# Convolution taps on TensorE, earlier roots and sums at two norms, and the last V products added straight to the stream

## The chip, the cores and the metric

The kernel runs on one core of a Trainium2 chip. The metric is the device time of one execution in microseconds (us); lower is better. The engines are named as the profile names them: PE (TensorE matmul), PEld (TensorE weight load), DVE (VectorE), ACT (ScalarE), POOL (GpSimd) and SP (SyncE, which here issues most DMAs).

## What is computed

One inference step of a two-layer encoder over 512 prompt tokens and 32 sample tokens (544 columns in all), width 1024. Each layer has a mixing block and a feed-forward block that looks up experts (PEER); each block is entered through an RMS norm with shift and scale, and left through a gate onto the stream `x`:

```python
h = rmsnorm(x, norm_mix_g[l]) * (1 + sc1) + sh1
if l % 2 == 0:      # layer 0
    a = a_lin * jax.nn.sigmoid(a_gate)
    a_conv = depthwise_causal_conv(ext_a, dw_a) + db_a        # 31 taps, 512 channels
    a_out = jax.nn.silu(layernorm(a_conv, ln_g, ln_b))
    ...             # b_out: pooled windows and a small product per group
    y = jnp.concatenate([a_out, b_out], axis=-1) @ w_out
...
x = x + g1 * y
h = rmsnorm(x, norm_ffn_g[l]) * (1 + sc2) + sh2
x = x + g2 * peer(h, ...)
...
return rmsnorm(x, final_g), ...
```

Six vectors per layer (`sh1` to `g2`) come from one more product, `silu(c) @ w_ada[l] + b_ada[l]`. `peer` is computed densely: all 16384 experts' products with U, a gate for each, and the product with V.

## The kernel before

Features lie on the 128 partitions and tokens on the free axis: X is 8 chunks of 128 features by 544 tokens. For norms and residuals the tokens are taken in two halves of 272 columns (`h` = 0 and 1) and the chunks in pairs (`i` = 0 to 3). Large products run in f16 with both operands split in a high and a low part, three passes each; ACT makes the high part of a weight slot (`high`, L1003) and DVE the low part (`low`, L1389), each for 4096 columns at a time. A PE output goes to one of the places of PSUM in turn; PE waits for the reader of a place before it writes it again. Each engine runs its own list in the order in which it is written, and waits on semaphores; no planner reorders anything.

The stretches that the change touches:

- **Mixing of layer 0.** PE computes 12 chunks of the input projection, and between them, and after them, the rows of the adaLN product (`ada_rows`, L680, 24 row groups, each with a 2 MB weight slot that SP loads once the buffer's former rows are done, L439). Meanwhile DVE computes the depthwise convolution with one instruction per tap and chunk (`conv_tap`, L1527 and L1531, 31 taps x 4 chunks, 574 columns), two chunks interleaved and the second of a pair 7 taps behind (`SOLO`). In between DVE makes the pooled windows (`pool_windows`, L1501), PE multiplies them (`pool_branch`, L699), ACT and DVE take the result (`take_pool`, L1051; L1553), and DVE splits a weight slot (`low(0, 1.0)`). When all four chunks are ready PE sums them over the channels with a matrix of ones (`column_sums`, L648), DVE centers, ACT squares, PE sums again, and DVE and ACT finish the layer norm and the activation (to L1579). The output projection is L618; its part over the pooled half runs ahead of the part over the convolution.
- **Feed-forward norms (norms 0 and 2).** After the output projection DVE adds each pair to X (`residual_pair`, L1380), ACT squares it (`square_pair`, L978), DVE adds the squares (L1626), PE sums them over the partitions (`half_sums`, L660), DVE scales (L1353), ACT takes the reciprocal root (`half_roots`, L984), and DVE refines it in four short instructions (L1355 to L1358), multiplies (L1365), ACT shifts and scales (L994), and DVE splits in two f16 parts (L1370, L1372). The first query weights are consumed as four PE pairs in the order (0,0), (1,0), (0,1), (1,1) (`first_slot`, `first_pair`, L711), with the sums of the second half between the first pair and the second.
- **End of the V phase (norms 1 and 3).** The last V group comes out in pairs (`last_v_group`, L834). DVE adds each pair to the accumulator (`add_pair`, L1821) and then the accumulator, times the gate, to X (`experts`, L1829); ACT squares X, and the norm follows as above. In the second layer the final norm and the output (`final`, L1837) end the program.

ACT must load a table before it uses a function that the loaded one lacks (`ACT_TABLE_LOAD` rows).

Of the kernel before, what the change touches and what calls it, by code (L numbers as in the profile page):

```python
# [33 lines left out]
P = 128  # L34
D = 1024
KD = D // P
# [35 lines left out]
SOLO = 7  # L72
WARM = 18
# [164 lines left out]
FIRST_USES = POOL_AT + KA  # L238
# [32 lines left out]
def build(nc, xT, vectors, state_a, state_b, state_c, w_pool, keys, whole_w, split_w, U, V,  # L271
          out_y, out_ap, out_as, out_bp, out_bs, out_cp, out_cs, gates_dram, act_dram, x_dram):
    with ExitStack() as ctx:
# [23 lines left out]
        arena = sb("arena", [P, 18176])  # L297

# [12 lines left out]
        def vecs(name):  # L311
# [19 lines left out]
                  H[:, :, :].rearrange("p k t -> p (k t)")[:, 0:SLOT], ring[:, 1, :], ring[:, 0, :]]  # L331

# [59 lines left out]
        x_ready, sq_ready, std_ready, xn_ready, h_ready = (sem(x) for x in "x_ready sq_ready std_ready xn_ready h_ready".split())  # L392
# [14 lines left out]
        squares_added = sem("squares_added")  # L407
        g_in, w_ready, acc_zero = sem("g_in"), sem("w_ready"), sem("acc_zero")
# [175 lines left out]
        def _(pe):  # L584
# [109 lines left out]
            def pool_branch(g):  # L694

                u = begin("dve")
# [5 lines left out]
            def first_pair(norm, i, h, of):  # L702
# [12 lines left out]
            def first_slot(norm, of):  # L715

                split_ready(0)
                for i, h in ((0, 0), (1, 0), (0, 1), (1, 1)):
                    first_pair(norm, i, h, lambda ph, k: of(h, ph, k))
                    if (i, h) == (0, 0):  # L720
                        half_sums(norm, 1, begin("dve"))
# [127 lines left out]
            for l in range(LAYERS):  # L849
                if l == 0:  # L850
# [31 lines left out]
                    for s in range(EARLY + 2 * len(BETWEEN), 20):  # L882
                        ada_rows(s)
# [13 lines left out]
                    column_sums(u_sum, CONV, range(KA), KA, conv_ready, 1, EA_PAD).then_inc(mm_done, 1)  # L897
# [3 lines left out]
                    pe.wait_ge(dve_read, 1 + KA)  # L901
# [56 lines left out]
        def _(act):  # L958
# [26 lines left out]

            def modulate_half(norm, h):

                half_roots(norm, h)
# [69 lines left out]
            for l in range(LAYERS):  # L1058
# [30 lines left out]
                if l == 0:  # L1089
# [4 lines left out]
                    for n, c in enumerate(BETWEEN):  # L1094
# [10 lines left out]
                    for g in range(KA):  # L1105
# [16 lines left out]
                    for k in range(KA):  # L1122
                        z_part(k, k + 1)
                    act.wait_ge(mod_ready, 3)
                else:
# [11 lines left out]
                    take_in_pair(0, 0)  # L1137
                    modulate_half(1, 1)
# [36 lines left out]
                high(1, U_SCALE)  # L1175
# [13 lines left out]

                take_pair(0, 0)  # L1190
                modulate_half(2 * l, 1)
                take_pair(1, 0)
# [72 lines left out]
                if not last:  # L1265
                    high(0, U_SCALE)
                w.take("dve", 5)
                for n, (i, h) in enumerate(((0, 0), (1, 0), (2, 0), (3, 0), (0, 1))):
                    act.wait_ge(x_ready, 8 * l + n + 1)
                    square_pair(i, h)  # L1270
                if last:
                    half_roots(3, 0)
                else:
                    modulate_half(1, 0)
                w.take("dve", 3)
                for i in range(1, 4):
                    act.wait_ge(x_ready, 8 * l + 4 + i + 1)
# [5 lines left out]
        def _(pool):  # L1283
# [24 lines left out]
            for l in range(LAYERS):  # L1308
                if l:
                    pool.wait_ge(x_ready, 1)  # L1310
# [8 lines left out]
        def _(dve):  # L1319
# [30 lines left out]
            def half_inverse_root(norm, h):  # L1350

                t, u = COLS[h], next_use()
                dve.tensor_scalar(stat[:, 0, t], ps_halves(u)[:, 0, :], 1.0 / D, EPS, ALU.mult, ALU.add).then_inc(dve_read, 1)  # L1353
                dve.wait_ge(half_root, 2 * norm + h + 1)
# [5 lines left out]
            def half_norm(norm, h, dst):  # L1360

                half_inverse_root(norm, h)
# [11 lines left out]
            def residual_pair(l, i, h):  # L1374

                v = ps_halves(next_use())
                for c in range(2):
                    k = 2 * i + c
                    for a, b, s in HALF_SEG[h]:
                        ins = dve.scalar_tensor_tensor(out=X[:, k, a:b], in0=v[:, c, a - h * HALF:b - h * HALF],  # L1380
                                                       scalar=mod[:, l, mod_at["g1"] * KD + k, s:s + 1],
# [47 lines left out]
            for l in range(LAYERS):  # L1429
# [54 lines left out]
                if l == 0:  # L1484
# [35 lines left out]
                    def conv_tap(c, i):  # L1520

                        if i == 0:
                            glu(c)
                            dve.wait_ge(glu_ready, c + 1)
                        tap = vecs("dw_a")[:, c * WA + i:c * WA + i + 1]
                        if i == 0:
                            ins = dve.tensor_scalar(CONV[:, c, :], EA[:, c, 0:wide], tap, vecs("db_a")[:, c:c + 1],  # L1527
# [5 lines left out]
                        if i < WA - 1:  # L1533
# [6 lines left out]
                    for n in range(2 * WA + SOLO):  # L1540
                        if n < 2 * WA:
                            conv_tap(2 * (n // WA), n % WA)
                        if n >= SOLO:
                            conv_tap(2 * ((n - SOLO) // WA) + 1, (n - SOLO) % WA)
# [4 lines left out]
                        if n in (54, 58):  # L1549
                            for g in range(KA - 1) if n == 54 else (KA - 1,):  # L1550
                                dve.wait_ge(z_high, g + 1)
# [404 lines left out]
```

## Time and profile before

| | before |
|---|---|
| median of 3 runs (lowest, highest) | 3646.64 us (3645.7, 3646.81) |
| profiled execution: time, span | 3645.32 us, 3643.5 us |
| PE busy; PEld busy | 3587.6 us (98%); 3010.3 us (83%) |
| DVE busy; ACT busy | 2617.2 us (72%); 1014.0 us (28%) |
| chain that ended last, by engine | PE 90%, DVE 7%, DMA 2%, ACT 1% |
| mean granted TensorE clock | 0.994 |

The span runs from the first instruction to the last; the profiled execution's own time is 1.82 us longer than its span and 1.32 us under the median. Times in the rows below count from the start of the span. A row of the timeline is a start, a duration, the engine, the source line, the operation, the tiles and shapes, and the count of instructions that were merged; the bracket gives the idle time before it and what released it.

### The profile page before, as it was taken

Reading aid. Unit: us, or ns where it says so; the run is one execution under the profiler, and the core shown is the slowest. Engines: PE = TensorE matmul, PEld = TensorE weight load, DVE = VectorE, ACT = ScalarE, POOL = GpSimd, SP = SyncE. Lnnn points to the kernel's source line nnn. Section 1 sums busy time; section 2 is a strip of 40 time slices with the busy share of each in tenths; the row PEclk is TensorE's granted clock in tenths of the full one; section 3 lists DMA queues with packets and bytes.
Section 4 is the critical chain, followed back from the end, with each engine's and each line's share of the span. In section 5 each row is a group of like instructions: output and inputs, shape, how many; then the busy total and the mean of one; then the engine's idle time right before and its main releaser. Section 6 shows DMA issues by size and latency. Waiting matters only on the chain.

```text
span 3643.5 us, 72966 instructions
## 1 busy us (share of the span) xinstructions
PE 3587.6 (98%) x31812; PEld 3010.3 (83%) x31812; DVE 2617.2 (72%) x4106; ACT 1014.0 (28%) x929; POOL 11.9 (0%) x34
## 2 busy tenths in 40 slices
PE   8899999999999999999999999999999999999998
PEld 5478888888888888888888888888888888888887
DVE  5979555566666888888865885565666488888887
ACT  3143334334331111111132432333333311111111
POOL 0000000000000000000000000000000000000000
PEclk9899999999999999999999999999999999999999
DMA  9821436364567444455323224454564765445551
GB/s 377 348 106 71 164 143 207 148 221 166 186 221 300 193 190 190 190 193 200 141 93 105 95 97 158 166 204 165 186 219 160 264 252 198 190 191 196 199 196 37
DMA packets 201130, 667.25 MB, mean 183 GB/s; under 512 B 11984, under 2 KB 157536, under 8 KB 157664
## 3 DMA queue, kind: packets, MB, share of 16 engines
q1 hardware_dynamic: 195504, 663.68, 49.1%
q8 instruction: 165, 2.70, 0.3%
q10 hardware_dynamic: 5392, 0.56, 0.1%
q14 instruction: 37, 0.30, 0.0%
q0 software_dynamic: 32, 0.01, 0.0%
HBM read 514.72 MB, written 149.49 MB: 182 GB/s over the span
## 4 chain that ended last, share of the span: by engine, by line
PE 90%; DVE 7%; DMA 2%; ACT 1%; issue 0%; SPq 0%; DVEq 0%; ACTq 0%
PE PS L771 38%; PE PS L815 38%; PE PS L630 4%; PE PS L801 3%; PE PS L737 2%; DVE arena L1531 2%; PE PS L618 2%; PE PS L711 1%; DVE ring L1389 1%; DMA ring<-whole_w 1%; PE PS L834 1%; ACT ring L1003 1%; DVE H L1365 0%; DMA arena<-gates_dram 0%; PE PS L750 0%
## 5 line engine op out<-in xcount | busy, mean ns | idle before, releaser
L771 PE MATMUL PS<-X,ring 128*128 128x272 f16 x12288 | 1437.0, 279 | 2.4 <-ACT arena L1188 2.4
L771 PEld LDWEIGHTS PS<-X,ring 128*128 128x128 f16 x12288 | 1198.9, 98 | 221.1 <-issue 2.9
L815 PE MATMUL PS<-arena,ring 128*128 128x272 f16 x11904 | 1379.2, 279 | 2.2 <-ACT H L1214 1.1
L815 PEld LDWEIGHTS PS<-arena,ring 128*128 128x128 f16 x11904 | 1164.6, 98 | 216.8 <-issue 2.7
L1389 DVE SCALAR_TENSOR_TENSOR ring<-ring 128x4096 f16<-128x4096 f32 x148 | 654.7, 4424 | 540.6 <-ACT ring L1003 532.1
L1003 ACT ACTIVATE ring<-ring 128x4096 f16<-128x4096 f32 x148 | 535.1, 3615 | 1174.2 <-PE PS L815 1137.5
L1801 DVE TENSOR_TENSOR ACC<-PS,ACC 128x544 f32<-128x544 f32 x496 | 351.5, 719 | 204.6 <-PE PS L815 204.6
L1214 ACT ACTIVATE H<-PS 128x544 f32<-128x544 f32 x256 | 159.9, 625 | 975.7 <-PE PS L771 975.7
L1791 DVE TENSOR_TENSOR arena<-arena 128x544 f32<-128x544 f32 x256 | 292.3, 1142 | 44.7 <-DMA arena<-act_dram 44.7
L1795 DVE TENSOR_TENSOR arena<-arena 128x544 f16<-128x544 f32 x256 | 185.8, 726 | 8.7
L737 PE MATMUL PS<-X,ring 128*128 128x272 f16 x1152 | 137.4, 279 | 3.9 <-DVE ring L1389 3.9
L1236 ACT COPY ACC<-PS 128x1024 f32<-128x1024 f32 x136 | 131.5, 1016 | 24.0 <-PE PS L801 24.0
L801 PE MATMUL PS<-arena 128*128 128x128 f16 x2176 | 136.4, 218 | 0.0
L737 PEld LDWEIGHTS PS<-X,ring 128*128 128x128 f16 x1152 | 112.6, 98 | 24.4 <-DVE ring L1389 4.3
L801 PEld LDWEIGHTS PS<-arena 128*128 128x128 f16 x2176 | 130.5, 97 | 2.6
L1744 DVE TENSOR_TENSOR arena<-pairs,arena 128x2048 f16<-128x2048 f16 x68 | 83.1, 1223 | 67.4 <-PE PS L801 67.1
L1793 DVE CAST arena<-arena 128x544 f16<-128x544 f32 x256 | 113.7, 444 | 8.8
L630 PE MATMUL PS<-arena,ring 128*128 128x272 f16 x960 | 111.4, 279 | 0.0
L630 PEld LDWEIGHTS PS<-arena,ring 128*128 128x128 f16 x960 | 93.9, 98 | 17.4
L618 PE MATMUL PS<-ACC,ring 128*128 128x272 f16 x768 | 89.6, 279 | 0.0
L1531 DVE SCALAR_TENSOR_TENSOR arena<-arena,vec 128x574 f32<-128x574 f32 x120 | 89.2, 811 | 0.5
L618 PEld LDWEIGHTS PS<-ACC,ring 128*128 128x128 f16 x768 | 75.2, 98 | 14.0
(177 smaller groups left out, 1780.6 us busy)
## 6 DMA issues: line engine op xcount, KB each, us to landing
ring<-U SPq DMA_DIRECT2D x64, 2048.0 KB, 10.6
ring<-V SPq DMA_DIRECT2D x64, 2048.0 KB, 7.8
act_dram<-H SPq DMA_DIRECT2D x64, 1088.0 KB, 5.0
gates_dram<-ACC SPq DMA_DIRECT2D x68, 1024.0 KB, 5.4
arena<-gates_dram SPq DMA_DIRECT2D x32, 2176.0 KB, 9.5
arena<-act_dram SPq DMA_DIRECT2D x64, 1088.0 KB, 5.0
ring<-split_w SPq DMA_DIRECT2D x17, 2048.0 KB, 8.1
arena<-whole_w SPq DMA_DIRECT2D x11, 2048.0 KB, 11.9
```

What stands on the lines that cost most here:

```text
L618: mm = pe.matmul(ps_halves(u)[:, c, :], parts[i // 2][:, pw, at:at + P], Z16[:, ph, k, COLS[h]], start=(start and n == 0 and k == ks[0]), ...
L630: mm = pe.matmul(ps_halves(u)[:, half, :], parts[lane][:, pw, k * 512 + m * P:k * 512 + (m + 1) * P], HM[l][:, ph, k, COLS[half]], start=( ...
L737: mm = pe.matmul(ps_halves(u)[:, half, :], parts[lane][:, pw, k * 512 + c % 4 * P:k * 512 + (c % 4 + 1) * P], H16[:, k, half, ph, :], star ...
L771: mm = pe.matmul(ps_halves(u)[:, half, :], parts[lane][:, pu, k * 512 + j * P:k * 512 + (j + 1) * P], H16[:, k, half, ph, :], start=(k == ...
L801: mm = pe.matmul(ps(u, 1024)[:, i * P:(i + 1) * P], E2[:, buf, b, :, e], G1[:, buf, n, b, :, e], start=(n == 0), stop=(n == 1))
L815: mm = pe.matmul(ps_halves(u)[:, half, :], parts[lane][:, pv, j * D + c * P:j * D + (c + 1) * P], WT[:, grp, pw, j, half * HALF:(half + 1) ...
L1003: act.activation(parts[lane][:, 0, :], raw[lane], ACT.Copy, scale=scale).then_inc(high_made[lane], 1)
L1389: dve.scalar_tensor_tensor(out=parts[lane][:, 1, :], in0=raw[lane], scalar=scale, in1=parts[lane][:, 0, :], op0=ALU.mult, op1=ALU.subtract ...
L1531: ins = dve.scalar_tensor_tensor(out=CONV[:, c, :], in0=EA[:, c, i:i + wide], scalar=tap, in1=CONV[:, c, :], op0=ALU.mult, op1=ALU.add)
L1791: dve.tensor_tensor(a, a, gate, ALU.mult).then_inc(wf_ready, 1)
L1795: dve.tensor_tensor(WT[:, grp, 1, j, :], a, WT[:, grp, 0, j, :], ALU.subtract).then_inc(w_ready, 1)
L1801: dve.tensor_tensor(acc, ps_halves(u), acc, ALU.add).then_inc(dve_read, 1)
```

## The change

Three edits.

1. Sixteen of the 31 taps of convolution chunk 3 move from DVE to PE (`TAPS_PE = 16`). ACT builds sixteen 128x128 diagonal matrices (the identity scaled by a tap), PE multiplies them with the shifted input in f32 and accumulates in one PSUM place (`conv_taps`), split in 8, 3 and 5 taps between the adaLN rows, and DVE adds the sum to its own 15 taps (`join`). The chunks are summed in the order 0, 1, 3, 2. The pooled windows come four steps earlier in DVE's list, and the four pool products are split in two and two.
2. At the feed-forward norms `half_roots` comes ahead of the square of the next half, or of the first query pair; a root of a spare column loads the table ahead (`load_root`); the sums of the second half are issued inside the first query pair, ahead of its last two chunks; `high(1)` moves behind the modulation of the second half.
3. At the end of V the accumulator goes onto X ahead of the last products (`experts`, now per chunk), and the last products go from PSUM, times the gate, onto X (`last_pair`), without the accumulator; two chunks of the second half are done while ACT takes the root (`second_chunks`).

```diff
+TAPS_PE = 16
-FIRST_USES = POOL_AT + KA
+FIRST_USES = POOL_AT + KA + 1
...
+            def conv_taps(u, first, last):
+
+                for i in range(first, last):
+                    for a, b, s in SEG:
+                        o = s * EA_PAD + i
+                        mm = pe.matmul(ps(u)[:, a:b], taps[i], EA[:, KA - 1, a + o:b + o],
+                                       start=(i == 0), stop=(i == TAPS_PE - 1))
+                return mm
...
                 for k in range(KD):
+                    if sums is not None and k == KD - 2:
+                        half_sums(norm, 1, sums)
...
-                    for s in range(EARLY + 2 * len(BETWEEN), 20):
-                        ada_rows(s)
+                    ada_rows(18)
+                    p0, p1, u_conv = (begin("dve") for _ in range(3))
+                    pe.wait_ge(taps_made, TAPS_PE)
+                    pe.wait_ge(glu_ready, KA)
+                    conv_taps(u_conv, 0, 8)
+                    ada_rows(19)
+                    conv_taps(u_conv, 8, 11)
                     ada_rows(20)
                     ada_turn(5)
                     pe.wait_ge(pool_in, 16)
                     pe.wait_ge(pooled, 1)
-                    for g in range(KA - 1):
-                        pool_branch(g)
+                    pool_branch(0, p0)
+                    pool_branch(1, p1)
                     ada_rows(21)
-                    pool_branch(KA - 1)
+                    conv_taps(u_conv, 11, TAPS_PE).then_inc(mm_done, 1)
+                    pool_branch(2, begin("dve"))
+                    pool_branch(3, begin("dve"))
                     ada_rows(22)
                     ada_rows(23)
                     ada_turn(6)
...
+            def load_root():
+
+                act.activation(spare[:, :], ones[:, 0:1], ACT.Abs_reciprocal_sqrt)
...
+                        if c in (6, 7):
+                            for i in range(8 * (c - 6), 8 * (c - 6) + 8):
+                                at = (KA - 1) * WA + i
+                                act.activation(taps[i], ident[:, :], ACT.Identity,
+                                               scale=vecs("dw_a")[:, at:at + 1]).then_inc(taps_made, 1)
...
-                for n, (i, h) in enumerate(((0, 0), (1, 0), (2, 0), (3, 0), (0, 1))):
-                    act.wait_ge(dve_read, first + n)
-                    square_pair(i, h)
+                for i in range(4):
+                    act.wait_ge(dve_read, first + i)
+                    square_pair(i, 0)
+                half_roots(2 * l, 0)
+                square_pair(0, 1)
                 modulate_half(2 * l, 0)
...
-                high(1, U_SCALE)
                 act.wait_ge(state_out, (64, 96)[l])
...
+                half_roots(2 * l, 1)
                 take_pair(0, 0)
                 modulate_half(2 * l, 1)
+                high(1, U_SCALE)
                 take_pair(1, 0)
...
+                    def join():
+
+                        u = next_use()
+                        dve.wait_ge(dve_step, done[KA - 1])
+                        for a, b, s in SEG:
+                            at = CONV[:, KA - 1, a + s * EA_PAD:b + s * EA_PAD]
+                            ins = dve.tensor_tensor(at, ps(u)[:, a:b], at, ALU.add)
+                        ins.then_inc(dve_read, 1)
...
+                    short = WA - TAPS_PE
+                    for n in range(2 * WA):
...
+                        if SOLO <= n < SOLO + WA:
+                            conv_tap(1, n - SOLO)
+                        elif SOLO + WA <= n < SOLO + WA + short:
+                            conv_tap(3, n - SOLO - short, TAPS_PE)
                         if n == 12:
                             low(0, U_SCALE)
-                        if n == 50:
+                        if n == 46:
                             pool_windows()
...
+                        if n == 54:
+                            pool_low(0)
+                            pool_low(1)
                         if n == 56:
                             low(0, 1.0)
+                        if n == 58:
+                            join()
+                            pool_low(2)
+                        if n == 60:
+                            pool_low(3)
...
+                def last_pair(i, h):
+
+                    dve.wait_ge(experts_begun, max(begun[2 * i, h], begun[2 * i + 1, h]))
+                    residual_pair(l, i, h, "g2")
...
+                for k in range(2):
+                    experts(k, 0)
+                last_pair(0, 0)
+                for k in range(2, 6):
+                    experts(k, 0)
+                last_pair(1, 0)
                 if not last:
                     low(0, U_SCALE)
...
                 if last:
-                    half_inverse_root(3, 0)
+                    half_inverse_root(3, 0, second_chunks)
                 else:
-                    half_norm(1, 0, lambda s, k: HM[1][:, s, k, COLS[0]])
...
+                    half_norm(1, 0, lambda s, k: HM[1][:, s, k, COLS[0]], second_chunks)
+                for k in range(4, 6):
+                    experts(k, 1)
+                last_pair(1, 1)
+                for k in range(6, KD):
+                    experts(k, 1)
+                last_pair(2, 1)
                 if last:
-                    final(range(3), 0)
-                experts(3, 1, add_pair(3, 1))
+                    final(range(2), 0)
+                last_pair(3, 1)
```

## Rows read from the trace of the kernel before

**Rows 1.** The chain that ended last, in order of time (start, duration, piece).
```profile
124.44 17.45 DVE arena L1531 x24
...
190.88 27.81 PE PS L618 x240
```

**Rows 2.** Timeline of DVE's taps, two chunks interleaved.
```profile
127.26 14.63 DVE L1531 SCALAR_TENSOR_TENSOR arena<-arena,vec 128x574 f32<-128x574 f32 x20
```

**Rows 3.** Timeline of PE beside the convolution: rows, pool products, column sums.
```profile
134.42 1.92 PE L680 MATMUL PS<-H,keyT 128*32 128x512 f32 x16
...
144.09 3.59 PE L680 MATMUL PS<-arena,keyT 128*32 128x512 f32 x16 [7.75 <-DMA arena<-whole_w]
...
151.97 3.40 PE L699 MATMUL PS<-arena,wpool 128*128 128x512 f32 x12
...
165.83 3.64 PE L680 MATMUL PS<-arena,keyT 128*32 128x512 f32 x16 [3.39 <-DMA arena<-whole_w]
...
171.97 6.49 PE L648 MATMUL PS<-arena,ones 128*128 128x512 f32 x12
...
180.98 1.74 PE L648 MATMUL PS<-arena,ones 128*128 128x512 f32 x4 [2.53 <-DVE arena L1531]
```

**Rows 4.** Timeline of weight loads in the first column sums (two chunks in turn).
```profile
16.75 0.41 PEld L648 LDWEIGHTS PS<-H,ones 128*128 128x128 f32 x3 [0.24 <-issue]
...
17.83 0.41 PEld L648 LDWEIGHTS PS<-H,ones 128*128 128x128 f32 x3 [0.24 <-issue]
```

**Rows 5.** Stretches: busy us of PE, PEld, DVE, ACT, POOL; granted clock; DMA share.
```profile
140.00:145.00 5.00, 0.91 (x8) 0.26 (x12) 4.97 (x5) 0.00 (x0) 0.00 (x0) 0.57 1.03 442
...
150.00:155.00 5.00, 5.00 (x30) 2.73 (x23) 4.96 (x10) 3.44 (x4) 0.00 (x0) 1.00 0.98 419
...
170.00:175.00 5.00, 4.73 (x13) 3.31 (x14) 4.97 (x7) 2.98 (x3) 0.00 (x0) 0.50 0.82 319
```

**Rows 6.** Timeline of ACT in the middle of the projection chunks.
```profile
96.00 0.62 ACT L1038 ACTIVATE arena<-PS 128x544 f32<-128x544 f32 x1 [9.05 <-PE PS L630]
```

**Rows 7.** Timeline of the layer norm behind the column sums.
```profile
185.82 4.42 DVE L1389 SCALAR_TENSOR_TENSOR ring<-ring 128x4096 f16<-128x4096 f32 x1
...
190.92 0.72 DVE L1343 TENSOR_SCALAR stat<-PS 128x544 f32<-128x544 f32 x1 [0.68 <-PE PS L648]
...
200.70 2.63 DVE L1579 TENSOR_TENSOR ACC<-arena,ACC 128x544 f16<-128x544 f32 x4
```

**Rows 8.** Timeline of the feed-forward norm of layer 0.
```profile
220.59 1.28 ACT L984 ACT_TABLE_LOAD   x1
...
222.34 0.44 DVE L1355 TENSOR_TENSOR stat<-stat 128x272 f32<-128x272 f32 x1 [2.12 <-ACT stat L984]
...
237.99 5.73 PE L711 MATMUL PS<-X,ring 128*128 128x272 f16 x48 [1.71 <-DVE ring L1389]
...
244.75 0.44 DVE L1353 TENSOR_SCALAR stat<-PS 128x272 f32<-128x272 f32 x1 [2.40 <-PE PS L660]
...
251.40 11.28 PE L711 MATMUL PS<-X,ring 128*128 128x272 f16 x96 [1.20 <-DVE X L1372]
```

**Rows 9.** Timeline of the same norm in layer 1.
```profile
2026.49 5.73 PE L711 MATMUL PS<-X,ring 128*128 128x272 f16 x48 [0.29 <-DVE ring L1389]
```

**Rows 10.** Timeline behind the V phase of layer 0.
```profile
1828.58 3.83 PE L660 MATMUL PS<-H,ones 128*128 128x272 f32 x16
...
1849.85 0.66 ACT L978 ACTIVATE H<-X 128x544 f32<-128x544 f32 x1 [1.19 <-DVE X L1829]
```

**Rows 11.** Timeline of the end of the program.
```profile
3620.75 8.50 PE L834 MATMUL PS<-arena,ring 128*128 128x272 f16 x72
...
3631.31 1.17 DVE L1829 SCALAR_TENSOR_TENSOR X<-ACC,mod,X 128x240 f32<-128x240 f32 x4
...
3633.23 1.19 PE L660 MATMUL PS<-H,ones 128*128 128x272 f32 x4 [1.22 <-ACT H L978]
3634.52 0.44 DVE L1353 TENSOR_SCALAR stat<-PS 128x272 f32<-128x272 f32 x1
```

More of the change, by code:

```diff
@@ L297, in build @@
         arena = sb("arena", [P, 18176])
+        taps_home = sb("taps", [P, 2 * P])
         def part(at, *shape, dt=F32):
@@ L331, in build @@
                   H[:, :, :].rearrange("p k t -> p (k t)")[:, 0:SLOT], ring[:, 1, :], ring[:, 0, :]]
+        taps = [home[:, i * P:(i + 1) * P] for home, n in (
+            (part(17040, 8 * P), 8), (early[:, 1464:1464 + 4 * P], 4), (part(11104, 2 * P), 2), (taps_home, 2)) for i in range(n)]
         BG = part(0, KD, T)
@@ L718, in first_slot @@
                 for i, h in ((0, 0), (1, 0), (0, 1), (1, 1)):
-                    first_pair(norm, i, h, lambda ph, k: of(h, ph, k))
-                    if (i, h) == (0, 0):
+                    within = begin("dve") if (i, h) == (0, 0) and norm % 2 == 0 else None
+                    first_pair(norm, i, h, lambda ph, k: of(h, ph, k), within)
+                    if (i, h) == (0, 0) and norm % 2:
                         half_sums(norm, 1, begin("dve"))
@@ L896, in _ @@
                     u_sum, u_sq, u0, u1 = (begin("dve") for _ in range(4))
-                    column_sums(u_sum, CONV, range(KA), KA, conv_ready, 1, EA_PAD).then_inc(mm_done, 1)
+                    for n, k in enumerate((0, 1, 3, 2)):
+                        if k == 3:
+                            pe.wait_ge(dve_read, 4)
+                        else:
+                            pe.wait_ge(conv_ready, k + 1)
+                        for a, b, s in SEG:
+                            mm = pe.matmul(ps(u_sum)[:, a:b], ones[:, :], CONV[:, k, a + s * EA_PAD:b + s * EA_PAD],
+                                           start=(n == 0), stop=(n == KA - 1))
+                    mm.then_inc(mm_done, 1)
                     column_sums(u_sq, SQ, range(KA), KA, sq_ready, KD + 1).then_inc(mm_done, 1)
@@ L1104, in _ @@
                     take_turn(5)
-                    for g in range(KA):
+                    for g in range(2):
+                        take_pool(g)
+                    w.take("dve")
+                    for g in range(2, KA):
                         take_pool(g)
@@ L1266, in _ @@
                     high(0, U_SCALE)
+                load_root()
+                first = w.dve.n + 1
                 w.take("dve", 5)
[L1268 to L1274, printed above, removed]
+                for i in range(4):
+                    act.wait_ge(dve_read, first + i)
+                    square_pair(i, 0)
+                norm = 2 * l + 1
+                half_roots(norm, 0)
+                square_pair(0, 1)
+                if not last:
+                    modulate_half(norm, 0)
+                first = w.dve.n + 1
                 w.take("dve", 3)
                 for i in range(1, 4):
-                    act.wait_ge(x_ready, 8 * l + 4 + i + 1)
+                    act.wait_ge(dve_read, first + i - 1)
                     square_pair(i, 1)
@@ L1309, in _ @@
                 if l:
-                    pool.wait_ge(x_ready, 1)
+                    pool.wait_ge(experts_begun, 1)
                     pool.memset(EC[:, :, 0:EC_PAD], 0.0).then_inc(pads_made, 1)
@@ L1358, in half_inverse_root, with half_norm @@
                 link(dve.tensor_tensor(stat[:, 2, t], stat[:, 1, t], stat[:, 2, t], ALU.mult))
-            def half_norm(norm, h, dst):
-                half_inverse_root(norm, h)
+            def half_norm(norm, h, dst, meanwhile=None):
+                half_inverse_root(norm, h, meanwhile)
                 t, made = COLS[h], (2 * norm + h) * KD
```

113 lines of the change are left out of this document (56 added, 57 removed).

## The prediction

> **What bounds the kernel now.** I read the chain of waits first. For most of the span it is PE's own work in the U and V phases, which the change leaves alone. What it touches are the short stretches where the chain leaves PE. The largest is the convolution: the chain runs there through DVE's taps (24 of them in one piece) and returns to PE only for the output projection at 190.88 us [rows 1]. The timeline of DVE has the price, 14.63 us for 20 interleaved taps, 0.73 each [rows 2]. The timeline of PE shows what PE does meanwhile: adaLN rows that wait for their weights, and holes of 7.75 and 3.39 us [rows 3]. So in this stretch PE has room and DVE has none. At the feed-forward norms the timeline shows short PE holes, 1.71 and 1.20 us in layer 0 [rows 8], 0.29 us at the same place in layer 1 [rows 9]. At the end of the program the last sums wait 1.22 us for the last square [rows 11].
>
> **Part 1, the taps.** DVE loses 16 taps of 0.73 us [rows 2], 11.7 us. It gains a join of two additions, 544 columns, put at 0.8 by the 0.72 us of a 544-column instruction [rows 7], and 0.2 because two more taps of chunk 2 run without a partner (an estimate). DVE's last tap ended just ahead of 180.98, where PE's last sum began [rows 3]; it comes at about 170.3.
>
> PE gains sixteen taps. The trace has no such tap, but the column sums are the same work, one chunk of 544 f32 columns with its weight loads: at full clock they follow each other every 17.83 - 16.75 = 1.08 us [rows 4]; at half clock three took 6.49, 2.16 each [rows 3, 5]. The pool products, whose weights differ from one to the next, took 3.40 us for three [rows 3], so a new weight costs no more than a repeated one. PE's list from the end of row group 18, 136.34 [rows 3], at full clock is: 16 taps 17.3; five row groups at 1.9 [rows 3] 9.5; four pool products at 1.13, 4.5; two turns and one round to ACT, 2.7 (an estimate): PE reaches the column sums at about 170.3, by accident with DVE's last tap. Four sums at 1.08 then end at 174.7 instead of 182.72 [rows 3].
>
> What hides what: ACT's sixteen diagonals, at most 0.62 us each by the 544-column row, fit in the 9.05 us holes that ACT has there [rows 6]. The slots of row groups 21 to 23 are loaded when groups 19 to 21 are done, so moving those behind taps moves SP's loads: 19 ends at 146.9 instead of 147.68, 20 at 152.1 (about 1 us later), 21 at 157.2. Group 23's load followed 21 and landed at 165.83 [rows 3]; by the same distance it lands at 165.4 and PE wants it at 166.8. That margin of 1.4 us is the thinnest; without it PE idles again. The pooled windows, moved up, start at about 136.0 and need ACT's copy of chunk 11, which follows PE's end of that chunk at 134.4 [rows 3]; cover about 0.7. The join waits for the taps' end at 162.7 and is wanted at 165.7; behind it on DVE stand two pool parts and three taps.
>
> Behind the sums nothing is edited. DVE centers (2.9, four times 0.72), splits a slot (4.42 [rows 7]) and reaches the scaling at about 182.3 instead of 190.92, where PE's square sums, slow at half clock, had been last [rows 7]. From there to the first part of z, the first 0.66 us of the four in [rows 7], DVE takes the same 10.4 us: 192.7 instead of 201.4. PE has done the pooled half of the projection by 191.8 and goes on at 192.7; before, it reached that point at 201.8 without a pause [rows 1]. **Part 1: -9.1 us.** If the square sums run at half clock, 0.6 to 2 less.
>
> **Part 2, norms 0 and 2.** In layer 0 a table load of 1.28 us and the square ahead of it stood before the root, and DVE waited until 222.34 [rows 8]. With both out of the way the root starts about 1.55 earlier, and DVE, which runs from there without a hole to the query weights' low part, frees PE 1.55 earlier; PE's own list ends 1.71 earlier, so the hole of 1.71 almost closes [rows 8]. In layer 1 no table is loaded there, and the hole is 0.29 [rows 9]: 0.2.
> The sums of half 1 came after the first pair, their result read 6.8 us after the pair began [rows 8]. Now they stand before the last two chunks, 36 products of 0.116 [rows 1] in, 4.2 us; the squares are summed about 4.5 after the pair can begin, so PE waits 0.3, then sums two chunks (1.0, a quarter of [rows 10]). The result is 1.1 earlier, and the root no longer stands behind the first pair's copy (0.25). Behind PE's new wait stand only the pair's last two chunks, and behind them ACT's copy. PE's hole of 1.20 before the third pair [rows 8] goes, less the 0.3: 0.95 in each layer. `high(1)`, moved behind the modulation, makes its low part about 2 us later against what surrounds it, and SP's next load with it; PE wants it only behind 11.28 us of pairs [rows 8], with 2 us to spare.
> **Part 2: -2.5 in layer 0, -1.15 in layer 1.** The bounds are 0 (the wait inside the pair eats it) and -4.4, the two holes of layer 0 and their like in layer 1.
>
> **Part 3, the end of V.** In layer 0 the sums run 3.83 us without a hole behind the pairs [rows 10], so earlier squares don't start the root earlier; the table load hides now, but DVE puts 1.1 us of other work in its place. The second half's last square, at 1849.85 [rows 10], is paced by DVE, whose list has become about as long with one group more and one less: -0.1. POOL's pad and its small load move up 5 us, covered on both sides.
> At the program's end PE's last three pairs end at 3629.25 [rows 11]. The last add of 1.17 ran to 3632.48 because the accumulator came first [rows 11]; now the pair goes to X at 3629.5 and ends at 3630.6. The sums of eight chunks, 3.83 by [rows 10], become PE's own: 3633.1 instead of 3634.42, and DVE's six parts of the output end at the same time. **Part 3: -0.1 and -1.3.**
>
> **The sum.** -9.1 - 2.5 - 1.15 - 0.1 - 1.3 = -14.1 against the profiled execution's 3645.3; the median is 1.3 above that, so 3632.5.
>
> A rule weighs against part 1. In the trace a chunk of the column sums has four weight loads, three of them 0.41 us together, within its 1.08 [rows 4]. The Trainium skill ("TensorE: Matmul & The Clock Gate", Part 3, on what overlaps) says that a weight load overlaps a running matmul only where the row group differs, and here all use the whole array. By that rule taps with loads in the open would cost about 0.55 more each, which is the third rival; the row, and the busy times of PE and PEld in the table, which add up to far more than the span, speak against it.
>
> **The rivals.**
> 1. *Half clock at the end of part 1.* The clock stood at 0.57 and 0.50 after PE's holes [rows 5]. If PE waits for group 23, the sums and the last row groups run at 2.16 and 3.6 instead of 1.08 and 1.9: 4.3 to 7 us lost, 3637 to 3640. For: the margin of 1.4. Against: PE has no hole between 136 and 168 by the list above, and the clock was 1.00 while PE was full with such f32 work [rows 5].
> 2. *The norms give nothing back*: the wait inside the pair or the later low part takes the hole's place. 3636 to 3637.
> 3. *Taps with open weight loads*, 16 x 0.55 = 8.8 more on PE's list, which is the bound: part 1 is nearly gone, about 3641.
> 4. *Slower: half clock throughout part 1.* Taps 34.6, row groups 18, pool products 9, turns 4.5, sums 8.6: from 136.3 the sums end at 211 instead of 182.7, 28 us late, about 3670. It decides from 14 us of loss, that is, with half of the stretch at half clock. Against: the first eight taps start at full clock, right behind projection chunks.
> 5. *The taps don't move the end* (row groups wait for their loads as before): only parts 2 and 3, about 3641.
>
> **Chances.** Forecast 0.64, range 3629 to 3636; rival 1 0.12, rival 2 0.10, rival 3 0.05, rival 4 0.05, rival 5 0.04. Eight in ten takes in the forecast and rivals 1 and 2: 3628 to 3639.5. About 0.2%, 7.3 us, is what a measurement of this kernel can tell from no change; that bound is 3639.3. Faster: forecast, rival 2 and most of rival 1, 0.84; same: the rest of 1, 3 and 5, 0.11; slower 0.05.
>
> **What would show it.** Right: 16 taps fewer on DVE at 0.73; PE at clock 1.00 from 136 to 170; about 1.08 us per tap; the first column sums ending near 174.7 and the output projection's second part near 192.7; no table load between the squares and the roots of norm 0; the sums of half 1 about 5.7 us into the first query pair; that pair starting near 227.4; the last sums ending 1.3 nearer to the last V pair. Wrong: a clock under 0.8 in that stretch, a hole before row group 22 or 23, taps over 1.3, a wait over 1 us inside the query pair, or a new hole before the query chunks that use `low(1)`.

## The result and the profile after

| | before | after |
|---|---|---|
| median of 20 runs (lowest, highest) | 3646.56 us (3644.74, 3647.46) | 3639.86 us (3634.12, 3642.62) |
| after to before | | 0.9982, 95% interval 0.9976 to 0.9988 |
| profiled execution: time, span | 3645.32 us, 3643.5 us | 3637.77 us, 3636.0 us |
| mean granted clock | 0.994 | 0.997 |
| forecast | | 3632.5 us (3628.0 to 3639.5) |

The change takes 6.7 us off the median where 14.1 were forecast, and the median lies 0.36 us above the range. The interval leaves 1 out, so the gain is real, but it is below the 7.3 us that the prediction put as the least that can be told from no change. By the profiled executions it is 7.55 us; the median after lies 2.1 us above its profiled execution, where the forecast added 1.3. The runs after also lie further apart: 8.5 us from the lowest to the highest, against 2.7 before. The one at a mean clock of 0.998 is the lowest, 3634.12; those at 0.997 have 3636.70 to 3637.77, those at 0.996 have 3638.57 to 3642.62.

To find where the gain went, read the timeline of PE at the same places in both traces, in order of time. Beside the convolution, which answers to [rows 3]:

```profile
136.48 8.84 PE L714 MATMUL PS<-arena 128*128 128x512 f32 x32
...
167.09 1.92 PE L688 MATMUL PS<-arena,keyT 128*32 128x512 f32 x16
...
170.70 4.49 PE L929 MATMUL PS<-arena,ones 128*128 128x512 f32 x16
176.84 4.51 PE L656 MATMUL PS<-arena,ones 128*128 128x512 f32 x16 [1.65 <-ACT arena L1002]
...
193.16 16.85 PE L626 MATMUL PS<-ACC,ring 128*128 128x272 f16 x144 [0.70 <-DVE ACC L1658]
```

The holes of 7.75 and 3.39 us are gone, the eight first taps take 8.84 us, 1.10 each, and the four column sums end at 175.19 instead of 182.72. Stretches of after, which answer to [rows 5] (busy us of PE, PEld, DVE, ACT, POOL; granted clock; DMA share):

```profile
140.00:145.00 5.00, 5.00 (x18) 2.62 (x18) 4.86 (x8) 0.00 (x0) 0.00 (x0) 1.00 1.02 436
170.00:175.00 5.00, 5.00 (x24) 3.08 (x23) 0.00 (x0) 3.70 (x2) 0.00 (x0) 1.00 0.32 70
280.00:285.00 5.00, 4.09 (x21) 2.81 (x22) 4.90 (x27) 2.78 (x2) 0.00 (x0) 0.66 0.66 220
1115.00:1120.00 5.00, 2.17 (x10) 1.50 (x11) 2.60 (x1) 3.78 (x2) 0.00 (x0) 0.75 0.55 226
```

The clock stays at 1.00 (2.4 GHz) beside the convolution, where it was 0.50 (1.2 GHz) to 0.57 before. But it falls at two places further on, whose PE products weren't edited (0.66 and 0.75). The timeline has them, with the norm of layer 0 ahead of them, which answers to [rows 8]:

```profile
193.17 1.28 ACT L1022 ACT_TABLE_LOAD   x1
...
212.06 0.44 DVE L1411 TENSOR_TENSOR stat<-stat 128x272 f32<-128x272 f32 x1 [0.50 <-ACT stat L1018]
...
227.69 4.34 PE L729 MATMUL PS<-X,ring 128*128 128x272 f16 x36
...
232.10 1.18 PE L668 MATMUL PS<-H,ones 128*128 128x272 f32 x4
...
233.40 0.44 DVE L1407 TENSOR_SCALAR stat<-PS 128x272 f32<-128x272 f32 x1 [1.35 <-PE PS L668]
...
280.91 7.40 PE L756 MATMUL PS<-X,ring 128*128 128x272 f16 x48 [1.96 <-DVE ring L1445]
...
1117.83 32.37 PE L834 MATMUL PS<-arena,ring 128*128 128x272 f16 x265 [3.33 <-DVE ring L1445]
...
2073.28 5.73 PE L756 MATMUL PS<-X,ring 128*128 128x272 f16 x48 [1.95 <-DVE ring L1445]
...
2907.70 42.56 PE L834 MATMUL PS<-arena,ring 128*128 128x272 f16 x366 [2.50 <-DVE ring L1445]
```

The same four places before (the query chunk behind a hole, and the first products of V, in layer 0 and layer 1):

```profile
292.23 5.73 PE L737 MATMUL PS<-X,ring 128*128 128x272 f16 x48 [1.97 <-DVE ring L1389]
...
1125.24 2.95 PE L815 MATMUL PS<-arena,ring 128*128 128x272 f16 x24 [1.08 <-ACT H L1214]
...
2080.73 5.73 PE L737 MATMUL PS<-X,ring 128*128 128x272 f16 x48 [1.97 <-DVE ring L1389]
...
2913.74 2.49 PE L815 MATMUL PS<-arena,ring 128*128 128x272 f16 x20 [1.08 <-DVE ring L1389]
```

The query chunk stands behind a hole of the same size in both, but after the change its 48 products took 7.40 us instead of 5.73 in layer 0. The hole ahead of V grew from 1.08 to 3.33 and 2.50 us. What stands ahead of V is in the chain that ended last, of after (start, duration, piece):

```profile
1076.55 15.41 DMA arena<-gates_dram
1092.37 11.59 DMA arena<-act_dram
...
1117.83 691.12 PE PS L834 x5952
...
2861.85 5.33 DMA gates_dram<-ACC
2867.25 15.14 DMA arena<-gates_dram
2882.79 11.04 DMA arena<-act_dram
...
2907.70 689.61 PE PS L834 x5952
```

and of before, where the chain takes that way in layer 1 alone and V's loop takes 689.61 us in layer 0 too:

```profile
2869.31 5.32 DMA gates_dram<-ACC
2874.70 14.66 DMA arena<-gates_dram
2889.77 9.98 DMA arena<-act_dram
...
2913.74 689.61 PE PS L815 x5952
```

Each row here ends where the next can begin: the first gates are loaded for V behind the store of the last, the first activations behind them, and DVE weighs and splits them and makes the low part of a weight slot before PE can multiply. The timeline of the border in layer 0 shows what changed there, before and then after (PE's last chunks of U; SP's issue of the first gates; DVE with the activations; its low part):

```profile
1079.51 44.64 PE L771 MATMUL PS<-X,ring 128*128 128x272 f16 x384
...
1086.63 14.30 SPq L539 DMA_DIRECT2D arena<-gates_dram  x2
...
1110.93 1.15 DVE L1791 TENSOR_TENSOR arena<-arena 128x544 f32<-128x544 f32 x1 [22.18 <-DMA arena<-act_dram]
...
1120.13 4.42 DVE L1389 SCALAR_TENSOR_TENSOR ring<-ring 128x4096 f16<-128x4096 f32 x1
```

```profile
1069.86 44.64 PE L790 MATMUL PS<-X,ring 128*128 128x272 f16 x384
...
1076.55 15.78 SPq L547 DMA_DIRECT2D arena<-gates_dram  x2
...
1103.98 1.15 DVE L1869 TENSOR_TENSOR arena<-arena 128x544 f32<-128x544 f32 x1 [24.88 <-DMA arena<-act_dram]
...
1113.18 4.42 DVE L1445 SCALAR_TENSOR_TENSOR ring<-ring 128x4096 f16<-128x4096 f32 x1
```

PE's last chunks begin 9.65 us earlier, and the first gates are asked for 10.08 earlier. So this chain starts as much earlier as PE does; it is the loads in it that take longer, 27.43 us from that issue to DVE's first step instead of 24.30. Before, V began 0.69 us behind the end of DVE's low part, after 0.23 behind it, so this path had 0.46 us to spare, and what it lost beyond that went into V's start. In layer 1 the store begins 7.46 us earlier (2861.85 for 2869.31) and V only 6.04. Layer by layer:

| place | before | after | moved by | forecast |
|---|---|---|---|---|
| first column sums end | 182.72 | 175.19 | -7.5 | -8.0 |
| output projection, second part | 201.8 | 193.16 | -8.6 | -9.1 |
| first query pair of layer 0 | 237.99 | 227.69 | -10.30 | -10.65 |
| query chunk behind the hole | 292.23 | 280.91 | -11.32 | -11.6 |
| V of layer 0 begins | 1125.24 | 1117.83 | -7.41 | -11.6 |
| V of layer 0 ends (start and 689.61 or 691.12) | 1814.85 | 1808.95 | -5.90 | -11.6 |
| query chunk behind the hole, layer 1 | 2080.73 | 2073.28 | -7.45 | -12.85 |
| V of layer 1 begins | 2913.74 | 2907.70 | -6.04 | -12.85 |
| span | 3643.5 | 3636.0 | -7.5 | -14.1 |

So the edited stretches gave about what was forecast, and 1.67 (7.40 - 5.73), 2.25 (3.33 - 1.08), 1.51 (691.12 - 689.61) and 1.42 (2.50 - 1.08), 6.85 us in all, went elsewhere.

### The profile page after: what moved, and what is told of

It reads as the page before. It is cut to its first block, busy times and chain, and to the rows that moved or that the text cites. A ratio compares the mean times of both kernels' runs of the same rounds, so it can differ in the third digit from the quotient of the medians.

```text
span 3636.0 us, 73149 instructions
## 1 busy us (share of the span) xinstructions
PE 3598.7 (99%) x31876; PEld 3018.5 (83%) x31876; DVE 2610.5 (72%) x4124; ACT 1019.2 (28%) x948; POOL 11.9 (0%) x34
## 4 chain that ended last, share of the span: by engine, by line
PE 91%; DVE 5%; DMA 3%; ACT 1%; issue 0%; SPq 0%; DVEq 0%; ACTq 0%
PE PS L834 38%; PE PS L790 37%; PE PS L638 5%; PE PS L820 3%; PE PS L756 3%; PE PS L729 1%; PE PS L626 1%; PE PS L688 1%; DMA arena<-gates_dram 1%; DVE ring L1445 1%; PE PS L853 1%; DMA ring<-whole_w 1%; DMA arena<-act_dram 1%; ACT ring L1040 0%; DVE X L1436 0%; PE PS L769 0%
## 5 line engine op out<-in xcount | busy, mean ns | idle before, releaser
L1828 DVE TENSOR_TENSOR arena<-arena 128x2048 f16<-128x2048 f16 x68 | 83.0, 1220 | 0.0
```

## The experiments

**The theory** of the runs that follow: two things take the gain back, half clock behind PE's holes, and the chain of transfers ahead of V, which ended just under PE's work before and takes longer now. The rivals: the edited steps themselves give less than the table says, or one of the three parts brings a cost of its own.

**PE kept busy in the holes.** Small f32 products, ones by ones, whose results are overwritten, stand ahead of PE's wait for the query chunk, and others ahead of V.

```diff
+                    u = begin("act")
+                    if c == 8:
+                        for _ in range(7):
+                            pe.matmul(ps(u)[:, 0:P], ones[:, :], ones[:, :], start=True, stop=True)
                     if c % 4 == 0:
                         split_ready(lane)
-                    u = begin("act")
...
                 drained()
+                for _ in range(10):
+                    pe.matmul(PS[:, place(w.use.n), 0:P], ones[:, :], ones[:, :], start=True, stop=True)
```

> The changed kernel, with 7 small f32 products of ones by ones put on PE ahead of the wait for the query chunk 8 (both layers) and 10 ahead of the V loop (both layers); their results are overwritten. Theory 1 (the gain is lost where PE stands still and the granted clock falls behind the hole): the first query chunk behind the hole takes 5.7 us again instead of 7.4, the V loop 689.6 instead of 691.1, the median falls by 2 to 4 us against the changed kernel (to about 3636 to 3638) and the spread of its runs shrinks. Theory 2 (the gain is lost in the DMA chain from the last gate store to the first V weights): the hole ahead of V stays near 3 us in layer 0 and 2.5 in layer 1, and the time stays within 1 us of the changed kernel, 3640.

Measured: 3635.12 us (3634.14 to 3635.7), 0.9969 of before [0.9957, 0.9981], 4.7 us under the median of after. The timeline of PE in layer 0:

```profile
279.34 1.73 PE L753 MATMUL PS<-ones 128*128 128x128 f32 x14
281.47 5.73 PE L759 MATMUL PS<-X,ring 128*128 128x272 f16 x48 [0.40 <-DVE ring L1450]
```

The same DVE step releases the chunk, at 281.47, but now the chunk takes 5.73 us. Both V loops take 689.44 us. So the clock costs what the table says. The spread is 1.6 us in six runs, instead of 8.5 in the twenty of after, which fits with the falls making the spread; the six runs of the next kernel, without fillers, lie 2.9 apart. V still begins late, at 1116.60 and 2905.51, 8.6 and 8.2 us earlier than before.

**First activations loaded earlier.** SP issues each lane's activations right behind its gates, instead of both gates and then both activations.

```diff
                         for k in range(2):
                             if k:
                                 sp.wait_ge(g_in, 16 * (l * BODIES + k))
                             sp.dma_start(GB[:, k * T * 8:(k + 1) * T * 8], view[k]).then_inc(g_in, 16)
-                        for k in range(2):
                             sp.wait_ge(act_stored[k], 16 * (l * BODIES + 1))
                             sp.dma_start(AB[:, k, :, :].rearrange("p j t -> p (j t)"), act_dram[:, k, :]).then_inc(act_in[k], 16)
```

> The changed kernel, with the load of the first activations for V put right behind the load of the first gates, ahead of the wait for their landing and of the second gates. Theory 2 (DMA chain ahead of V): the hole ahead of V shrinks from 3.3 and 2.5 us to the 1.1 that stood there in layer 0 before, and the median falls by 3 to 5 us, to about 3635 to 3637. Theory 1 (clock behind holes): only the clock loss behind that hole goes, 1.5 us; the loss behind the query hole stays. If neither holds, 3640.

Measured: 3634.45 us (3632.01 to 3634.95), 0.9966 [0.9954, 0.9978], 5.4 us under after. V begins at 1116.25 and 2904.86, behind a hole of 1.08 in both layers, as before the change. Both query chunks fell to half clock in the profiled execution, which the first remedy mends and this one leaves:

```profile
281.58 7.40 PE L755 MATMUL PS<-X,ring 128*128 128x272 f16 x48 [1.97 <-DVE ring L1444]
...
2070.19 7.40 PE L755 MATMUL PS<-X,ring 128*128 128x272 f16 x48 [1.97 <-DVE ring L1444]
```

**The taps alone**, the kernel before with part 1:

```diff
+TAPS_PE = 16
-FIRST_USES = POOL_AT + KA
+FIRST_USES = POOL_AT + KA + 1
...
+                    conv_taps(u_conv, 0, 8)
+                    ada_rows(19)
+                    conv_taps(u_conv, 8, 11)
...
+                        if n == 58:
+                            join()
```

> The kernel before with part 1 alone (the sixteen taps on PE, the pooled windows four steps earlier). Forecast's term: the output projection's second part 8.8 to 9.1 us earlier. If the stages behind it moved along, the time would be 3637.5. By theories 1 and 2 part of it is given back at the query hole (1.7) and ahead of V (up to 2.2 and 1.4, and 1.5 of clock): 3639 to 3643.

Measured: 3643.98 us (3640.64 to 3645.56), 0.9993 [0.9984, 1.0002]. Alone, the largest part can't be told from no change. The timeline of PE shows that it met a small form of rival 1 in the profiled execution:

```profile
156.75 1.92 PE L686 MATMUL PS<-arena,keyT 128*32 128x512 f32 x16 [1.03 <-DMA arena<-whole_w]
...
177.76 6.20 PE L654 MATMUL PS<-arena,ones 128*128 128x512 f32 x16 [1.65 <-ACT arena L997]
```

Row group 21 waits 1.03 us for its weights, and behind the hole of 1.65 the square sums take 6.20 instead of 4.51. The query pair comes 6.94 earlier than before (231.05), not 8.8. At V the hole is 2.98, and the loop behind it takes 691.28. In the chain, the loads of gates and activations ahead of it take 15.26 and 11.39 us; from the start of the last gate store (5.32) to the landing of the activations it is 32.45.

**The norms and the end of V alone**, the kernel after with part 1 undone:

```diff
-TAPS_PE = 16
-FIRST_USES = POOL_AT + KA + 1
+FIRST_USES = POOL_AT + KA
...
-                    conv_taps(u_conv, 0, 8)
-                    ada_rows(19)
-                    conv_taps(u_conv, 8, 11)
...
-                        if n == 58:
-                            join()
```

> Parts 2 and 3 without part 1. The forecast's terms give -5.0 us, 3641.5. Layer 0's share of them (2.5) stands ahead of the V wait of layer 0: by theory 2 most of it is lost there, and 1.2 of layer 1 as well: -1.5 to -3, 3643.5 to 3645. By theory 1 the loss depends on where the query hole falls: -3.3 to -5.

Measured: 3643.28 us (3641.67 to 3646.64), 0.9991 [0.9982, 1.0]. The two halves bring -2.5 and -3.2 against the 3646.48 that ran beside them, and the whole change -6.7: they add up, within a microsecond, to what the whole gives, each with its own losses. V's holes are 1.42 and 1.08 here, and the loads ahead of the first take 13.19 and 10.07 us behind a store of 7.15, 30.89 from the store's start, less than with the taps; the query chunk of layer 1 took 7.40, that of layer 0 took 5.73.

**Both remedies on after** (the fillers ahead of the query chunk and the earlier load) and **both on before**. The edits are the two above, without the fillers ahead of V.

> The changed kernel with both remedies: 7 small products on PE ahead of the wait for query chunk 8, and the first V activations loaded right behind the first gates. If the shortfall is the sum of the two (1.66 of clock per query hole; 2.2 and 1.4 of hole and 1.5 of clock ahead of V), the span is 3629.5 to 3630.5, the median about 3631.5 to 3632.5, the time that was forecast for the change alone, and the first query chunks take 5.7. If a third loss is left, the median stays at 3634 or above.

> The kernel before with the same two remedies. In its profile no granted clock fell behind a hole and the holes ahead of V were 1.1 us, so if the two remedies only give back what the change lost, the time is 3644.5 to 3646.5 and the distance to the changed kernel with both remedies is 13 to 15 us, the sum of the forecast's terms. If the remedies are worth as much here (5 us or more, 3641), the changed kernel had no loss of its own and the forecast's terms were too large.

Measured: on after 3631.58 us (3631.4 to 3633.07), 0.9960 [0.9947, 0.9974]; on before 3646.39 us (3644.8 to 3647.55), 1.0000 [0.9991, 1.0009]. This pair decides. The remedies are worth nothing on the kernel before and 8.3 us on the one after, and with them in both the change is worth 14.8 us, against a forecast of 14.1. So the three parts together bring what was forecast, and what was missing are these two things. V now begins earlier, by the chain:

```profile
1114.31 689.61 PE PS L836 x5952
...
2901.30 689.61 PE PS L836 x5952
```

Against before that is 10.93 and 12.44 us earlier. The two remedies alone give 4.7 and 5.4, which is more than 8.3 together: with the earlier load V's hole is 1.08 and the clock doesn't fall there, so that loss is in both numbers.

**Both kernels profiled again**, unchanged, to see what a second execution repeats.

> The kernel before once more, for one more profile. If the chain from the last gate store to the first V weights is longer in the changed kernel for a reason of its own, the first gates land here about 20.3 us after the store was issued and the holes ahead of V are about 1.1 again; if it is only scatter from run to run, one of the two layers shows 21 us or more.

> The changed kernel once more, for one more profile. If the clock's fall behind a hole is chance, the query holes of 1.96 us in layer 0 and layer 1 need not repeat what the first profile showed (a fall in layer 0 only); if it hangs on the place in the program, layer 0 shows 7.4 us again and layer 1 5.7. The holes ahead of V: 3.3 and 2.5 again if the longer chain belongs to the kernel, 1.1 if it was scatter.

Measured: 3647.29 and 3637.83 us. In the second execution of after, the chain has

```profile
1075.55 15.14 DMA arena<-gates_dram
1091.09 11.28 DMA arena<-act_dram
...
1116.25 691.28 PE PS L834 x5952
...
2071.88 7.40 PE PS L756 x48
```

The late V repeats, with holes of 2.74 and 2.28, and the fall of the clock behind the first. But now the query chunk of layer 0 is at full clock and that of layer 1 at half, the other way round from the first execution: which of the holes sets the clock back differs from execution to execution. Before shows the same holes of 1.97 and no fall, and in the chain

```profile
1088.31 14.32 DMA arena<-gates_dram
1103.03 10.19 DMA arena<-act_dram
```

The two loads ahead of V are longer with the change, 15.13 to 15.41 and 10.84 to 11.59 us in both executions and layers, against 14.32 to 14.72 and 9.98 to 10.19. From the start of the last gate store to the landing of the first activations the chain takes 31.76 to 32.81 us with the change and 30.44 to 30.75 without it. So V's chain starts with PE, and is 1.0 to 2.4 us longer.

**Why are these loads longer?** Two candidates were tried on the kernel before. The first gives every later PSUM use another place, as the join does; it adds a small unused product, and a copy of it:

```diff
-FIRST_USES = POOL_AT + KA
+FIRST_USES = POOL_AT + KA + 1
...
+                    extra = begin("dve")
+                    pe.matmul(ps(extra)[:, 0:P], ones[:, :], ones[:, :], start=True, stop=True).then_inc(mm_done, 1)
...
+                    dve.tensor_copy(carrier[:, 3:4], ps(next_use(), 1)).then_inc(dve_read, 1)
```

> The kernel before with one more use of a PSUM place behind the pool products (a small product whose result one tiny copy reads), so that every later product lies in the next place, as in the changed kernel; no tap moves. If the longer chain ahead of V comes from the shifted places, the first gates land 20.9 to 21.2 us after the last store's issue, the first activations take 10.8 to 11.6, and the holes ahead of V are 2.2 to 3.3. If not: 20.2 to 20.6, 10.0 to 10.2, 1.1 to 1.3.

The second has the new tensors and semaphores, unused:

```diff
+        taps_home = sb("taps", [P, 2 * P])
...
+        spare = sb("spare", [P, 1])
...
+            pool.memset(taps_home[:, :], 0.0)
+            pool.memset(spare[:, :], 0.0)
```

> The kernel before with the two new SBUF tensors and the two new semaphores of the change, the tensors cleared by POOL at the start and not used. If the longer chain comes from what lies where, the first gates land 20.9 to 21.2 us after the last store's issue, and the holes ahead of V are 2.2 to 3.3. If not: 20.2 to 20.6, and 1.1 to 1.3.

Measured: 3650.23 and 3645.24 us, one execution each. The chain of the first, then that of the second:

```profile
1092.28 13.29 DMA arena<-gates_dram
1105.98 10.08 DMA arena<-act_dram
```

```profile
1086.49 14.22 DMA arena<-gates_dram
1101.12 10.12 DMA arena<-act_dram
```

Both have the short chain, 30.40 and 30.58 us from the store's start, and V's holes are 1.08 to 1.16. Neither the places nor the addresses, each alone, explain it. The first kernel is slower for a reason of its own: its column sums waited 10.02 us for the added copy, ended at 188.73 instead of 182.72, and V began 4.9 us later than before.

**Another split of the taps**, with both remedies on after: 7, 4 and 5 instead of 8, 3 and 5, so that row group 19 comes one tap earlier.

```diff
-                    conv_taps(u_conv, 0, 8)
+                    conv_taps(u_conv, 0, 7)
                     ada_rows(19)
-                    conv_taps(u_conv, 8, 11)
+                    conv_taps(u_conv, 7, 11)
```

> The changed kernel with both remedies and the taps split 7, 4 and 5 instead of 8, 3 and 5. In the changed kernel row group 19 began 1.2 us after its weights had landed, and the weights of group 23, two links further, ended PE's list ahead of the column sums. If that chain sets the end of the stretch, the first column sums end up to 1.0 us earlier and the median falls to about 3630.7; if DVE's last tap sets it, no change, 3631.6.

Measured: 3632.37 us (3630.03 to 3632.47), 0.9961 [0.9947, 0.9974], no difference from the split before. The timeline of PE:

```profile
156.28 1.92 PE L687 MATMUL PS<-arena,keyT 128*32 128x512 f32 x16 [0.65 <-DMA arena<-whole_w]
```

Group 19 ends at 146.16 instead of 147.89 in the run of both remedies, and the refill of its slot is issued as much earlier, but group 21, which uses it, now waits 0.65 for its weights and begins at 156.28 instead of 156.21; the sums begin at 171.15 instead of 171.08. The load that was asked for earlier didn't land earlier, so moving the tap gained nothing.

## Why the prediction fell short

**Part 1, -9.1: -8.6.** Taps of 1.10 (1.08 in the prediction), clock 1.00, the sums' end at 175.19 for 174.7, the second part of z at 193.16 for 192.7. Row group 23 had no hole ahead of it, so the thin margin held here; in the run of the taps alone group 21 had one of 1.03, and the square sums, with the clock down, cost 1.69 us, inside the 0.6 to 2 that the prediction set aside. Rival 3 fell. By the rule that it rests on (the Trainium skill, "TensorE: Matmul & The Clock Gate", Part 3, on what overlaps) the taps would have taken about 1.6 us each, an estimate; the trace disagrees, with 8.84 us for eight.

**Part 2, -2.5 and -1.15: about -2.7 in layer 0, and -1.55 in layer 1 with part 3's share of layer 0.** The first query pair of layer 0 moved 1.7 further than the projection (1.55 forecast, and the hole of 1.71 is gone), and the chunk behind the hole another 1.02 (0.95). DVE's wait for the root went from 2.12 [rows 8] to 0.50, 1.62 less. The sums inside the pair stand 4.41 us behind its start (4.2) and their result is read 5.7 behind it, with no hole inside the pair. In layer 1 the hole of 0.29 [rows 9] went too: between V's end in layer 0 and the query chunk, norm 1 and norm 2 together moved 1.55 (1.25 forecast). Rival 2 fell. Of a table change the Trainium skill ("ScalarE: Activation LUTs", "What ACT_TABLE_LOAD costs") says about 2.66 us, its drain included. Here the load took 1.28 [rows 8], the root began where it ended, at 221.88, and DVE's wait became 1.62 shorter with the load and a square out of the way.

**Part 3, -1.3 at the end: -1.46** (V of layer 1 to the end of the span, 729.76 before and 728.30 after). Its share of layer 0 is about -0.3 (-0.1 forecast): from V's end to the products behind the hole of 0.99 in norm 1, at 1858.30 before and 1852.09 after, it is 43.45 and 43.14. Norm 2 keeps -1.24 of the 1.55 above (-1.15 forecast).

**The step that failed** is the first paragraph's clause that the U and V phases are "PE's own work", "which the change leaves alone", and with it the sum, which takes every microsecond gained ahead of them to the end of the program and so puts the border between U and V at nothing. At that border the trace of before had a hole of 1.08; in layer 1 the chain passes there through two loads, 14.66 and 9.98 us, and in layer 0 DVE's path behind them had 0.46 us to spare. These rows say that transfers and DVE's work end there about when PE does. With the change this chain started as much earlier as PE, but its loads took longer, and most of that came out ahead of V: 2.25 and 1.42 us, and 1.51 of clock behind the first hole. I read the chain for the places where it left PE for long, and not this border. The trace of before couldn't show that the loads would take longer, but it did show that this path had almost nothing to spare.

The second omission is the clock. The prediction had it as a rival inside part 1, where the convolution's holes are, and there it held. The holes of 1.97 in the query chunks, unchanged in size, weren't looked at; one of them cost 1.67 us in the profiled execution. A fall cost 1.5 to 1.7 us wherever it was seen, so four places could give 6 to 7 of the 8.5 us over which the runs of after spread (an estimate); the run with the fillers, at 1.6, agrees. That the median run, 2.1 us above the profiled one, had one fall more fits its mean clock, 0.996 against 0.997, and isn't shown place by place. The median also lies in the 3637 to 3640 of rival 1, by chance: PE didn't wait for group 23, and the sums ran at full clock.

**Left open.** In 8 profiled query holes of 1.96 to 1.97 us without the change (before, before again, and the two kernels with one trait of it) the clock never fell; in 10, of 1.95 to 1.97 us, with a part of it or all (after, after again, the earlier load, the taps alone, the norms alone) it fell 5 times. What makes the difference isn't settled, and it isn't the taps alone, since one fall was without them. Nor is it settled why the loads ahead of V take longer with the taps: from the store's start the chain takes 31.71 to 32.81 us in the six profiled with them (after, after again, the taps alone) and 30.40 to 30.89 in the seven without.

## What to carry to other kernels

When you take time from a stage ahead of a long PE loop, go to every later point where PE waits at all, even for 1 us, and ask what else ends there, and how much it has to spare: transfers, and the engine behind them. A chain that starts as much earlier as PE still holds PE up when it takes longer. A hole that the sum leaves as it is isn't free either, for the clock may fall behind it; compare the time of the same products on both sides of the change. Then repair what is late: two edits that were worth nothing on the kernel before were worth 8.3 us on the one after, more than the change by itself.

## What the runs showed of the hardware

- Behind holes of 1.95 to 1.97 us PE's next 48 products took either 5.73 or 7.40 us, in executions of one program. Behind the holes ahead of V the clock fell at 2.74, 2.98 and 3.33 us, and didn't at 2.50, 2.28 and less. Behind the hole of 1.65 ahead of the square sums it fell in the run of the taps alone (6.20 us) and not after the whole change (4.51).
- With seven f32 products of 128 columns, 1.73 us of PE time, ahead of such a hole, the 48 products behind it took 5.73 us in all eight profiled cases, two of them on the kernel before, where the clock hadn't fallen either.
- An f32 tap of 544 columns with its four weight loads takes 1.10 us at full clock, with PE busy in all of the 5 us from 140 on and PEld in 2.62 of them.
- A load asked for earlier need not land earlier: with the tap split changed, the refill for group 21 was issued at 146.22 instead of 147.95, and the group began at 156.28 instead of 156.21, behind a wait of 0.65 us.
